# Placing the interleaved projections of a differential attention after the probability transposes

## The edit

In the loop that lays out an attention, the stage of other work is taken after the flip and the product of the iteration, where it stood between the scores and the flip.

```diff
     for i in range(n + 3):
         if i < n:
             out.append((kind + "_scores", d, i))
-        if i >= 1 and between:
-            out.append(between.pop(0))
         if 2 <= i < n + 2:
             out.append((kind + "_flip", d, i - 2))
         if i >= 3:
             out.append((kind + "_pv", d, i - 3))
+        if i >= 1 and between:
+            out.append(between.pop(0))
     return out + between
```

## What the kernel has to compute

```python
def _diff_attention(...):
    ...
        p = _causal_probs(qb, k, start, scale, slopes)
        a = p[:, :, 0] - lam * p[:, :, 1]
        return jnp.einsum('bhqk,bhkd->bhqd', a.astype(v.dtype), v)
...
def _layer(...):
    h = _rms(x, g_mix)
    z = h @ w_in
    dq, dk, dv, cq, ckv, kr, cb, cc, cx, gates = jnp.split(z, offsets, axis=-1)
    y_d = _diff_attention(dq, dk, dv, ...)
    y_m = _mla(cq, ckv, kr, ...)
    y_c = _short_conv(cb, cc, cx, conv_w)
    ...
    x = x + mixed @ w_out
    x = x + _peer(_rms(x, g_ffn), w_query, sub_keys, u_experts, v_experts)
    x = x + jax.nn.sigmoid(_rms(x, g_ple) @ w_ple_gate) * (p_i @ w_ple_proj)
```

## Baseline

| | |
|---|---|
| median of 3 runs | 3827.07 us (3821.15 to 3829.15) |
| the profiled execution, and its span | 3829.15 us, 3827.3 us |
| busy: TensorE, VectorE, ScalarE, GpSimd | 77%, 68%, 39%, 35% of the span |
| moved by DMA | 1298.67 MB, mean 339 GB/s |
| chain that ended last, by engine | PE 45%, DVE 19%, DMA 17%, ACT 12%, issue 5% |

### Profiler output for the unedited kernel

The page is one execution under the profiler, slowest core; times in us unless marked ns, Lnnn a source line. Parts: engine busy times, 40 slices in busy tenths (PEclk is TensorE's granted clock), DMA queues, the critical chain, the costliest instruction groups (busy, mean ns, idle before and its releaser), DMA issues.

```text
span 3827.3 us, 28838 instructions
## 1 busy us (share of the span) xinstructions
PE 2951.0 (77%) x8144; PEld 1505.0 (39%) x8144; DVE 2591.3 (68%) x5239; ACT 1480.6 (39%) x3998; POOL 1352.7 (35%) x1033
## 2 busy tenths in 40 slices
PE   7599758767998788866989778767998785555556
PEld 4354624534446333533436334534446331111112
DVE  2411587875667986876667976876667987777773
ACT  2220234457433334458432344448533342222222
POOL 0000043333333443334332533333333435555551
PEclk9789879888999899888999899888999897777778
DMA  4124279888998999989998999888999999999994
GB/s 161 69 78 155 114 316 371 348 323 341 378 376 348 373 383 390 386 356 386 404 382 342 391 384 378 334 351 340 389 394 358 384 382 416 422 422 422 422 421 182
DMA packets 182400, 1298.67 MB, mean 339 GB/s; under 512 B 20320, under 2 KB 21856, under 8 KB 26592
## 3 DMA queue, kind: packets, MB, share of 16 engines
q0 software_dynamic: 147456, 1073.81, 69.9%
q1 hardware_dynamic: 34784, 223.01, 14.8%
HBM read 1294.64 MB, written 2.10 MB: 339 GB/s over the span
## 4 chain that ended last, share of the span: by engine, by line
PE 45%; DVE 19%; DMA 17%; ACT 12%; issue 5%; POOL 1%; SPq 0%; DVEq 0%; ACTq 0%; POOLq 0%
DMA ring<-in_uv,experts 14%; PE ps_sum L1295 12%; PE ps_act L1529 8%; PE ps_act L1357 7%; PE ps_act L1402 7%; DVE ring L1171 6%; DMA wt<-in_weights 4%; PE ps_dve L1357 3%; DVE x L1180 3%; PE ps_dve L1557 2%; ACT L747 2%; ACT L535 2%; ACT area_e L535 2%; ACT diag L755 1%; ACT weight L749 1%
## 5 line engine op out<-in xcount | busy, mean ns | idle before, releaser
L505 POOL DMA_INDIRECT ring<-in_uv,experts x1024 | 1350.2, 1319 | 2400.5 <-DVE x L1180 923.0
L1295 PE MATMUL ps_sum<-ring,diag 128*128 128x512 f32 x2120 | 1252.2, 736 | 690.8 <-ACT diag L755 684.1
L1171 DVE SCALAR_TENSOR_TENSOR ring<-ring,h_ffn 128x1024 f32<-128x1024 f32 x1024 | 1231.2, 1219 | 186.5 <-DMA ring<-in_uv,experts 180.3
L1295 PEld LDWEIGHTS ps_sum<-ring,diag 128*128 128x128 f32 x2120 | 449.6, 227 | 1372.5 <-ACT diag L755 950.7
L1180 DVE SCALAR_TENSOR_TENSOR x<-ring,weight,x 128x1024 f32<-128x1024 f32 x494 | 633.3, 1282 | 208.4 <-ACT weight L749 205.9
L747 ACT ACTIVATE dots<-dots 128x1 f32<-128x1 f32 x1024 | 205.4, 201 | 1384.2 <-DVE ring L1171 1381.9
L1529 PE MATMUL ps_act<-wt,area_h 128*128 128x512 f32 x768 | 340.0, 597 | 8.0 <-DMA wt<-in_weights 7.7
L1402 PE MATMUL ps_act<-area_h,wt 128*128 128x256 f32 x1536 | 343.5, 382 | 2.6 <-ACT area_h L521 2.6
L1357 PE MATMUL ps_act<-wt,area_h 128*128 128x512 f32 (+1 forms) x768 | 330.0, 589 | 5.2 <-ACT area_h L521 5.1
L749 ACT ACTIVATE weight<-dots,gate 128x1 f32<-128x1 f32 x1024 | 301.6, 295 | 34.1
L1402 PEld LDWEIGHTS ps_act<-area_h,wt 128*128 128x128 f32 x1536 | 292.0, 191 | 57.6 <-issue 15.2
(11 more groups left out here) (176 smaller groups left out, 2207.1 us busy)
## 6 DMA issues: line engine op xcount, KB each, us to landing
wt<-in_weights SPq DMA_DIRECT2D x192, 1024.0 KB
ring<-in_uv,experts POOLq DMA_INDIRECT x1024
wt<-in_weights SPq DMA_DIRECT2D x12, 512.0 KB
wt<-in_weights SPq DMA_DIRECT2D x4, 768.0 KB
x<-in_x SPq DMA_DIRECT2D x4, 512.0 KB, 5.2
area_y<-in_keys SPq DMA_DIRECT2D x4, 512.0 KB, 9.8
area_f<-in_keys SPq DMA_DIRECT2D x4, 512.0 KB, 10.8
area_f<-in_ffn_rows SPq DMA_DIRECT2D x4, 512.0 KB, 3.9
```

The lines of the kernel that those rows point to most:

```text
L505: pool.indirect_dma_start(ring[:, row.slot, :], None, a[f"uv{row.step // 2}"][:, :], bass.IndirectOffsetOnAxis(ap=experts[:, row.step % 2, ...
L1171: dve.scalar_tensor_tensor(u, u, 1.0, h_ffn[:, row.tile, :], ALU.mult, ALU.mult, accum_out=dots[:, row.j:row.j + 1]).then_inc(dots_ready, 1)
L1295: ins = pe.matmul(ps_sum[:, b, :], diag[:, row.pe_before % DIAGS, :], ring[:, row.slot, D + b * 512:D + (b + 1) * 512], start=row.pe_first ...
```

## On the chip

Slower: a run takes 0.74% more time than it did.

The changed kernel takes 3846.2 us (median of 4 runs, 3844.36 to 3851.16) beside 3824.11 us for the kernel before: a ratio of 1.0074, 95% interval 1.0049 to 1.0097. It is slower, by 22 us. The prediction had +55 us. Four more executions of the changed kernel on record, the profiled one among them, took 3851.71 to 3862.6 us, so the step may be some microseconds larger.

What follows compares the result with a forecast made beforehand. The prediction took the engines' lockstep waits, TensorE and VectorE for each other, to bound differential attention. 54 us in three passes plus 8 us in the first gave +62 us, taken as +55 us: 3882 us, between 3842 and 3920.

Steps and rivals of the forecast that it cites:

- the wait behind the scores: Differential attention: with the flip right after the scores, TensorE stands still for VectorE's work, some 5.7 us where rows are served.
- The first pass: Differential attention without rows and with narrow scores: about 1.5 us lost in each of five slots, 8 us.
- the sum for the three passes with rows: Differential attention of the three passes serving expert rows: net loss of about 3.6 us in each of 15 slots, 54 us.
- VectorE's chain between scores and flip: In slots with rows: 2.6 us of score work, about one row and 1.4 us of flip work, some 5.7 us.
- The 2.1 us of wait per slot: Before the change, TensorE's wait for VectorE in each of 20 slots with a projection ahead of a flip.
- the 41.9 us: TensorE's waits in all passes of the kernel before, 23.4 + 18.5 us, spread by the prediction over 20 slots.
- What was given back: Time regained where rows wait for their transfer: the sum of +62 us was lowered to +55 us for it.
- The prediction's rival: Differential attention: flip ready early, most of the 41.9 us of waits go, about 3790 us; chance of faster 0.07.

## Looking back

### Why the prediction had the direction and missed the size

**The cause of the measured outcome.** The kernel became 22 us slower (ratio 1.0074, 1.0049 to 1.0097) for two reasons, less a gain that hid part of them. In the first pass, which has no expert rows, TensorE waits bare between the scores and the flip: 13.4 us more in the traces, and with the order changed in that pass alone the kernel took 3831 us beside 3822 us, 9 us slower. In the three passes with rows the attention grew by 30 us in the traces, because the moved stages changed which rows TensorE adds and at which stage: with four rows of each pass at flips and products given to VectorE, four rows of the projections behind them to TensorE, and nothing else changed, the kernel took 3807 us instead of 3846 us. Neither half of the change does this alone: with the new order and every row left with its old engine the kernel took 3832 us beside 3822 us, 10 us slower where the new order in the first pass alone gave 9 us, and with the old order and the new list of rows 3792 us. The same re-dealing made later parts shorter, above all the second pass's latent attention and mixing, from 321 us to 304 us.

**The direction and the wait behind the scores held.** The prediction said that TensorE would stand still for VectorE's score and flip work, which the projection had hidden. In the first pass the trace shows it: idle time of 2.1 to 2.8 us ahead of each of the six flips that follow scores; before, three of these had none, two had 1.4 us, and one had 8.8 us, behind the taps, which now stand ahead of a later flip. With the flip moved ahead of the scores and the projection left where the change put it, that pass was back at 90.2 us, and the kernel took 3798 us, against 3832 us for the changed order with the same split of rows. So in that pass it is the flip behind the scores that costs, not the projection's place behind the product. In the passes with rows the bare wait shows where no row stands behind the scores, 6.43 us ahead of the fourth flip of the second pass. The direction of the whole is in part luck: only the first pass slowed down by the mechanism of the prediction; the growth in the other three came from a re-dealing of rows that it had left out.

**The first pass was sized too small.** The prediction took 8 us; the stretch grew by 13.4 us. Of this 9.9 us are more idle time of TensorE (23.0 us instead of 13.2 us, the stretch less its busy time), the same in all five kernels that have this order in the first pass. The other 3.5 us are more busy time (80.66 us instead of 77.12 us) for the same 327 products, at a granted clock of 0.90 instead of 0.94. This part is not steady: in those five kernels it was 0.6 to 3.7 us. In the changed kernel two of the five projections behind a standstill of 2.1 to 2.8 us ran partly at 1.2 GHz, one of them 8.76 us long where one of the kernel before took 7.17 us at 2.4 GHz; the other three took 7.1 us, all at 2.4 GHz. The Trainium skill, in Perfetto Trace Analysis, section Matmul Optimizations, says that the matmul engine scales its power with its use, so that products should run back to back. This trace agrees in part, with 0.80 over that one projection, but 1.00 over three others behind such standstills.

**The step that failed is the sum for the three passes with rows,** 3.6 us in each of 15 slots, 54 us. It took VectorE's chain between scores and flip, some 5.7 us, less 2.1 us of wait there before, as time that TensorE loses in every slot, and put at nothing what TensorE's own rows do in it. The chain was of about that length (5.3 us on average over six slots of the second pass, 3.7 and 5.1 us in the other two). But with the new order and every row added by the engine that added it before, TensorE was idle in the attention of these passes for 77.3 us instead of 75.3 us: about 2 us in place of 54. The flips did wait longer, 52.2 us instead of 30.3 us, which is 22 us; the idle time ahead of rows' products fell at the same time from 38.2 us to 18.3 us. Rows can fill the standstill: with the four rows swapped, two rows took 3.70 us of one, and 1.60 us of it were left, while two standstills of the same stretch that hold no row stayed at 6.97 and 6.43 us. The same split of rows with the flip behind or ahead of the scores differed by only 12 us over the three passes' attention, in single profiles that lie 1 to 5 us apart for the same stages. The 2.1 us of wait per slot were misread too: 8.8 us of the 41.9 us belong to a flip behind the taps, and the waits for rows' weights in the slots were not counted.

**What was left out is that the list of stages also deals the rows.** The diff moves one stage per iteration, and the prediction, like the description of the change, counted the rows beside a projection as staying with it. But rows are dealt by running sums along the list. The flips of heads 0 and 2, which had no row, now got one each, TensorE's by the running share, and 155 rows changed sides, 123 of them behind the attention. Of the rows served in the third pass only 9 changed, none behind the attention; that attention grew by 9.9 us like the others, and the part from its latent sums to the end of the mixing stayed (302.7 and 302.5 us).

A row for TensorE at such a flip costs its own products. ScalarE makes its weight matrix only behind the exponentials of the scores just taken and an activation table load of 1.28 us, and TensorE stood for 6.61 us until it came. But VectorE had the flip's data ready only 0.2 us earlier, and with that row given to VectorE TensorE still stood for 6.43 us. What the row adds is 3.78 us of products ahead of a flip whose data were there; behind the standstill they ran at a granted clock of 0.50, where those of a row inside a projection took 1.88 us at 1.00. The Trainium skill, in ScalarE: Activation LUTs, section What ACT_TABLE_LOAD costs, gives about 1283 ns for the load and a drain of about 1380 ns more for a switch. The load agrees; but here the next function began 1.31 us after the exponentials had ended (702.97 to 704.28), so no drain of that length shows. That the table load in particular matters was not tried.

A row at the product's stage runs inside the projection and moves the next scores back by 1.88 us. Giving VectorE only the rows at the flips shortened the three stretches by 20 us in the traces, where all four swaps gave 36 us; in time it was 11 us of 39 us, with intervals that overlap (1.0028 to 1.0062 and 1.0049 to 1.0097). Swapping the rows at the products as well took the kernel from 3836 us to 3807 us. How much either kind is worth by itself stays open.

**What was given back was underrated and had another cause.** The prediction allowed 7 us, for rows that would be found landed later. About 22 us came back outside the attention, and the part of the second pass with most of it followed the split alone: 304 to 307 us in four kernels with the new split, 314 to 321 us in four with the old one, in either order. TensorE's idle time in it lies apart more clearly, 45 to 47 us and 56 to 57 us. With the old order and the new split the kernel took 3792 us, 30 us faster than before. Why this pattern of rows suits the latent attention better was not settled, and it is no rule: in the fourth pass, where 48 rows behind the attention changed sides, the same part took 310 to 313 us in the kernels with the new split and 308 to 309 us in those with the old one.

**The prediction's rival** had most of the waits ahead of the flips go and the time at about 3790 us. They grew from 41.9 us to 51.6 us, so it did not come about. The kernel with the flip ahead of the scores came near that time, at 3798 us, but not in that way: its flips still waited 38.2 us for VectorE.

### What to carry to other kernels

Where one list sets the order of the stages and also deals out background work by running sums, a small move of one stage deals all that follows anew: compare the dealt lists of the two kernels before reading a difference as the move's own, and hold the dealing fixed to measure the move. A wait on a neighbour's chain costs only what no ready work fills; background work helps in such a gap when its inputs are ready, and hurts when it stands ahead of work that is ready and that others wait for. To hide a chain, put the consumer ahead of the producer's next round, as with the flip ahead of the scores, which took the first pass from 102.8 us back to 90.2 us. Where the clock differs between profiles, compare an engine's idle time in a stretch as well as the stretch's length.

### What was not expected of the hardware

A standstill of TensorE of 2 to 3 us in an otherwise busy stretch can cost more than itself, and need not. In the first pass of the changed kernel two of five projections behind one took 8.76 us and 8.29 us instead of 7.17 us (granted clock 0.80 over the longer), the other three 7.1 us at 1.00. Over the five kernels with this order it was 8 of 25, at different places of the same stage list; what decides it is not shown. Behind the standstill of 6.61 us the four products for a row ran at 0.50 throughout and took 3.78 us, where four inside a projection took 1.88 us at 1.00.
